# Channel mixers by seven half-size products in place of eight, in float16

**Profiler page.** How to read it: one execution, slowest core, us unless ns; L and a number is a source line. 1 busy time by engine, 2 the same in 40 slices (tenths; PEclk the granted TensorE clock), 3 DMA queues, 4 the chain that set the end, 5 groups by cost and what they waited for, 6 DMA issues and landing times.

```text
span 5301.4 us, 78538 instructions; the slowest of 8 cores (5293.2 to 5301.4 us)
## 1 busy us (share of the span) xinstructions
PE 5062.0 (95%) x33556; PEld 3296.7 (62%) x33556; DVE 1630.0 (31%) x3157; ACT 631.5 (12%) x1098; POOL 811.2 (15%) x724
## 2 busy tenths in 40 slices
PE   6999999986989999999999999999999899999997
PEld 4666666654656666666556666666665566666654
DVE  4222222325322222223532222233442222222244
ACT  2000000223120000003210000011002100000122
POOL 0111111110111111111211111111111111111111
PEclk8999999997999999999999999999999999999998
DMA  6777777663767777776757777776776677777765
GB/s 111 68 72 76 74 74 74 66 64 29 68 65 76 72 76 74 75 72 62 73 57 75 74 76 72 76 71 68 75 74 64 68 74 74 75 74 75 73 61 105
DMA packets 1405100, 381.71 MB, mean 72 GB/s; under 512 B 1398808, under 2 KB 1402300, under 8 KB 1402496
## 3 DMA queue, kind: packets, MB, share of 16 engines
q0 software_dynamic: 1395968, 354.46, 70.1%
q1 hardware_dynamic: 8788, 22.22, 1.2%
HBM read 722.24 MB, written 8.95 MB: 138 GB/s over the span
## 4 chain that ended last, share of the span: by engine, by line
PE 93%; DVE 3%; ACT 1%; DMA 1%; issue 1%; SPq 0%; DVEq 0%; ACTq 0%
PE bank_u L370 88%; PE bank_u L360 1%; PE bank_u L342 1%; DVE sig_u L550 1%; DVE buf_u L716 1%; DMA x_tok_u<-xin 1%; DMA ptok_u<-pin 0%; DVE st_u L665 0%; PE bank_u L402 0%; PE bank_u L397 0%; PE bank_u L966 0%; DVE yo_u L990 0%; PE bank_u L283 0%; PE bank_u L454 0%; ACT fjunk_u L976 0%
## 5 line engine op out<-in xcount | busy, mean ns | idle before, releaser
L370 PE MATMUL bank_u<-xn_u,wsl_u 128*128 128x348 bf16 (+1 forms) x21888 | 3283.9, 311 | 21.1 <-DVE sig_u L550 16.1
L370 PEld LDWEIGHTS bank_u<-xn_u,wsl_u 128*128 128x128 bf16 x21888 | 2135.3, 98 | 1165.9 <-issue 31.4
L370 PE MATMUL bank_u<-buf_u,wsl_u 128*128 128x348 bf16 (+1 forms) x9456 | 1429.4, 311 | 7.4 <-DVE buf_u L798 4.2
L370 PEld LDWEIGHTS bank_u<-buf_u,wsl_u 128*128 128x128 bf16 x9456 | 924.2, 98 | 508.4 <-issue 8.2
L503 ACT ACTIVATE sg_u<-sg_u 128x1042 f32<-128x1042 f32 x176 | 188.7, 1072 | 3137.5 <-DVE sg_u L496 3137.5
L511 DVE TENSOR_TENSOR ut_u<-bank_u,rstdF_u 128x348 f32<-128x348 f32 x528 | 241.4, 513 | 1028.8 <-PE bank_u L370 1022.9
L468 DVE SCALAR_TENSOR_TENSOR h_u<-bank_u,h_u 128x348 f32<-128x348 f32 (+1 forms) x576 | 263.3, 513 | 954.1 <-PE bank_u L370 909.6
L496 DVE TENSOR_TENSOR sg_u<-bank_u,rstdF_u 128x348 f32<-128x348 f32 x528 | 241.4, 513 | 797.8 <-PE bank_u L370 771.5
L325 POOL DMA_DIRECT2D wsl_u<-ffn_w_up x176 | 200.9, 1142 | 1223.9 <-PE bank_u L370 1060.3
L325 POOL DMA_DIRECT2D wsl_u<-ffn_w_down x192 | 221.4, 1153 | 1078.2 <-PE bank_u L370 745.8
L325 POOL DMA_DIRECT2D wsl_u<-ffn_w_gate x176 | 201.1, 1143 | 1030.8 <-PE bank_u L370 973.7
(11 more groups left out here) (119 smaller groups left out, 1290.7 us busy)
## 6 DMA issues: line engine op xcount, KB each, us to landing
wsl_u<-ffn_w_gate POOLq DMA_DIRECT2D x176, 512.0 KB, 6.8
wsl_u<-ffn_w_up POOLq DMA_DIRECT2D x176, 512.0 KB, 6.8
wsl_u<-ffn_w_down POOLq DMA_DIRECT2D x128, 480.0 KB, 6.5
wsl_u<-ffn_w_down POOLq DMA_DIRECT2D x64, 448.0 KB, 6.1
wsl_u<-c_w_in POOLq DMA_DIRECT2D x48, 512.0 KB, 6.6
wsl_u<-a_w_in POOLq DMA_DIRECT2D x32, 512.0 KB, 6.9
wsl_u<-ple_w_gate POOLq DMA_DIRECT2D x32, 512.0 KB, 6.8
x_tok_u<-xin SPq DMA_DIRECT2D x8, 1024.0 KB, 13.5
```

The costliest lines, as they stand in the source:

```text
L370: last = nc.tensor.matmul(pset[ti][:, 0:tn], lhsT=ws[:, k, :], rhs=rhs_fn(k, t0, tn), start=(k == 0), stop=(k == nk - 1))
```

**Starting point.**

| | before |
|---|---|
| time, median of 3 (lowest, highest) | 5302.95 us (5300.82, 5768.13) |
| the profiled execution: its time, its span on the slowest core | 5302.41 us, 5301.4 us |
| TensorE (PE) busy | 5062.0 us, 95%, 33,556 products |
| TensorE weight loads (PEld) busy | 3296.7 us, 62% |
| VectorE (DVE) busy | 1630.0 us, 31% |
| ScalarE (ACT) busy | 631.5 us, 12% |
| GpSimd (POOL) busy | 811.2 us, 15% |
| software DMA queue | 354.46 MB, 70.1% of 16 engines' span |
| chain of work that ended last | PE 93%, DVE 3%, ACT 1%, DMA 1%, issue 1% |
| granted TensorE clock, mean per core | 0.973 to 0.975 of full speed |

**Computes.**

```python
def _swiglu(x, w_gate, w_up, w_down):
    return (jax.nn.silu(x @ w_gate) * (x @ w_up)) @ w_down
...
for i in range(DEPTH):
    h = h + 0.5 * _swiglu(_rmsnorm(h, W['ffn1_norm'][i]), W['ffn1_w_gate'][i], W['ffn1_w_up'][i], W['ffn1_w_down'][i])
    a = _rmsnorm(h, W['mix_norm'][i])
    ...
    h = h + m
    h = h + 0.5 * _swiglu(_rmsnorm(h, W['ffn2_norm'][i]), W['ffn2_w_gate'][i], W['ffn2_w_up'][i], W['ffn2_w_down'][i])
    gate = jax.nn.sigmoid(_rmsnorm(h, W['ple_norm'][i]) @ W['ple_w_gate'][i])
    h = h + gate * (p[i] @ W['ple_w_proj'][i])
y = _rmsnorm(h, W['final_norm'])
```

**Change tried.** Tokens are padded to 1044 and halved to 522 (`NH`), again cut in two accumulator banks of 261 columns (`NS`). In the channel mixers each weight is taken as a two by two grid of 128-column blocks, and a `unit` (256 hidden or output columns) makes its four quarter results from seven products in place of eight (Strassen's scheme in a form that shares sums). Sums of weight blocks are made on VectorE (`prep_weights`), sums of token operands on VectorE as the operand is made (`make_xt`, at the start partly on GpSimd), and the quarters are put together from accumulators and ScalarE copies. Operands of the mixers are float16, scaled by the row factor of the norm before. The pieces are five (8, 8, 8, 10 and 10 blocks), a down unit contracts 4 or 5 block pairs, and four accumulator slots of two banks rotate. Mixer weights lie in memory as whole blocks. Weights of the stage behind a mixer are loaded only once the mixer's plan has ended. Buffers have fixed addresses with no barriers between stages, and waits follow the addresses. Inputs and outputs are feature-major, with no transposes of them in the kernel.

```diff
-PIECES = [(0, 15), (15, 30), (30, 44)]
...
+NH = TH // 2
+NS = NH // 2
...
+PIECES = [(0, 8), (8, 16), (16, 24), (24, 34), (34, 44)]
+KP = 8
...
+SCRATCH = 4096
...
+                t = view("wsl", [16, 128], BF16, SLOT[s])
+                src = wd[name][l].rearrange("(k p) c -> p k c", p=128)[:, k0:k0 + nk, c0:c0 + 128]
+                dst, key = t[:, 0:nk, :], ("wl", s)
...
+                s = (2, 0, 1)[n % 3]
+                t = view("raw", [4, nk, 128], F16, RAW[s])
+                if kind == "d":
+                    f0, d = j
+                    src = bass.AP(wd[nm, "d", l].tensor, f0 * 128 * D + d * nk * 512 * 128, [[nk * 512, 128], [1, nk * 512]])
+                else:
+                    src = wd[nm, kind, l][j]
+                dst, key = t[:].rearrange("p a k c -> p (a k c)"), ("wr", s)
...
+            S.dma("pool", [], [dst], key, lambda: nc.gpsimd.dma_start(out=dst, in_=src))
...
+        def wpump(upto):
+            while wst["issued"] < min(len(plan), upto + 1):
+                i = wst["issued"]
+                if i > 0 and plan[wst["used"]][0] != plan[i][0] and not (plan[i][0] == "ffn" and plan[i - 1][0] == "std"):
                     return
+                wissue()
...
+        def make_xt(i, eng="dve"):
+            kind, g, xo = nst["spec"]
+            c0, c1 = 2 * i, 2 * i + 1
...
+            def hs(out, c, n):
+                if eng == "pool":
+                    tt(eng, out, hg[c - c0][:, n * NH:(n + 1) * NH], sF[:, n * NH:(n + 1) * NH], ALU.mult)
+                    return
+                stt(eng, out, h[:, c, n * NH:(n + 1) * NH], gcol(g, c), sF[:, n * NH:(n + 1) * NH], ALU.mult, ALU.mult,
+                    more=[gcol(g, c)])
+            hs(xo[:, 0, i, :], c0, 0)
+            hs(xo[:, 1, i, :], c1, 0)
+            hs(tmp[:], c0, 1)
+            hs(xo[:, 2, i, :], c1, 1)
+            tt(eng, xo[:, 4, i, :], tmp[:], xo[:, 0, i, :], ALU.subtract)
+            tt(eng, xo[:, 5, i, :], xo[:, 2, i, :], xo[:, 4, i, :], ALU.subtract)
+            tt(eng, xo[:, 6, i, :], xo[:, 2, i, :], tmp[:], ALU.subtract)
+            tt(eng, xo[:, 3, i, :], xo[:, 1, i, :], xo[:, 5, i, :], ALU.subtract)
...
+        def h_final(d, xn_eng="act"):
+            if nst["spec"] is None:
+                return
+            norm_sq(d)
+            if nst["spec"][0] == "std":
+                make_xn(d, xn_eng)
+            elif nst["spec"][0] == "ffn" and d % 2 == 1:
+                make_xt(d // 2)
...
+        def cap():
+            tsc("pool", sqc[:], sqc[:], 1.0 / SMAX, ALU.max)
+            tsc("pool", sF[:], rstdF[:], SMAX, ALU.min)
...
+        def product(lhs, rhs, s, nk, start, ks=None, each=False):
+            ks = list(range(nk)) if ks is None else ks
+            def emit(sub):
+                last = None
+                for k in sub:
+                    for a in range(2):
+                        last = nc.tensor.matmul(ps[:, 2 * s + a, 0:NS], lhsT=lhs[:, k, :], rhs=rhs[:, k, a * NS:(a + 1) * NS],
+                                                start=(start and k == 0), stop=(k == nk - 1),
+                                                skip_group_check=not start)
+                return last
...
+        def prep_weights(i):
...
+            a11, a12, a21, a22 = (fl(raw[:, q]) for q in range(4))
+            s1, s2, s4 = (fl(nw[:, q, 0:nk]) for q in range(3))
+            tt("dve", s1, a21, a22, ALU.add)
+            tt("dve", s2, s1, a11, ALU.subtract)
+            tt("dve", a21, a11, a21, ALU.subtract)
+            tt("dve", s4, a12, s2, ALU.subtract)
+            fst["nw"][i] = nw
...
+        def unit(ent, rhs, evac, first=False, joint=False, prep_next=True):
...
+            L = {1: raw[:, 0], 2: raw[:, 1], 7: raw[:, 2], 4: raw[:, 3], 5: nw[:, 0], 6: nw[:, 1], 3: nw[:, 2]}
+            R = {1: rhs[:, 0], 2: rhs[:, 1], 3: rhs[:, 2], 4: rhs[:, 3], 5: rhs[:, 4], 6: rhs[:, 5], 7: rhs[:, 6]}
...
+                product(L[1], R[1], X, nk, True)
+                copy(t1, X)
+                stats_step()
+                product(L[5], R[5], Y, nk, True)
+                copy(t5, Y)
+                stats_step()
+                if prev is not None:
+                    prev()
+                    stats_step()
+                W = None
+            wst["used"] += 1
+            wpump(i + 2)
+            tU = tnew()
+            product(L[6], R[6], X, nk, False)
+            copy(tU, X)
+            stats_step()
+            if W is None:
+                W = take()
+                product(L[2], R[2], W, nk, True)
+                stats_step()
+            evac(0, t1, slot_ap(W))
+            fst["free"].append(W)
+            if prep_next and i + 1 < len(plan) and plan[i + 1][0] == "ffn":
+                prep_weights(i + 1)
+            product(L[3], R[3], Y, nk, False)
+            stats_step()
+            evac(1, tU, slot_ap(Y))
+            fst["free"].append(Y)
+            product(L[7], R[7], X, nk, False)
+            stats_step()
+            evac(3, t5, slot_ap(X))
+            def last_product():
+                product(L[4], R[4], X, nk, False)
+                evac(2, None, slot_ap(X))
+                fst["free"].append(X)
+            fst["prev"] = last_product
+            place_of.pop(i)
+        def ffn(nm, l, xo, ho):
...
+            def evac_gate(q, t, psl):
+                mi, ni = quarter[q]
+                if t is None:
+                    flush()
+                    t = tnew()
+                    tt("dve", halves(t), psl, h2(rn(ni)), ALU.mult)
+                else:
+                    tt("dve", halves(t), psl, halves(t), ALU.add)
+                    flush()
+                    tt("dve", t[:], t[:], rn(ni), ALU.mult)
+                act(t[:], t[:], AF.Silu)
+                fst["defer"].append(lambda: stt("dve", sgr[:, mi, ni * NH:(ni + 1) * NH], t[:], 0.5, rn(ni), ALU.mult, ALU.mult))
...
+            def evac_up(jj):
+                def evac(q, t, psl):
+                    mi, ni = quarter[q]
+                    dst = {0: ho[:, 0, jj, :], 1: b12[:], 2: ho[:, 1, jj, :], 3: ho[:, 2, jj, :]}[q]
+                    sg = sgr[:, mi, ni * NH:(ni + 1) * NH]
+                    if t is None:
+                        flush()
+                        tt("dve", h2(dst), psl, h2(sg), ALU.mult)
+                    else:
+                        tt("dve", halves(t), psl, halves(t), ALU.add)
+                        flush()
+                        tt("dve", dst, t[:], sg, ALU.mult)
+                    if q == 1:
+                        tt("dve", ho[:, 4, jj, :], b12[:], ho[:, 0, jj, :], ALU.subtract)
+                    elif q == 3:
+                        tt("dve", ho[:, 5, jj, :], ho[:, 2, jj, :], ho[:, 4, jj, :], ALU.subtract)
+                        tt("dve", ho[:, 6, jj, :], ho[:, 2, jj, :], b12[:], ALU.subtract)
+                    elif q == 2:
+                        tt("dve", ho[:, 3, jj, :], ho[:, 1, jj, :], ho[:, 5, jj, :], ALU.subtract)
+                return evac
...
+            def evac_down(d2, final):
+                def evac(q, t, psl):
+                    mi, ni = quarter[q]
+                    d = 2 * d2 + mi
+                    hh = h[:, d, ni * NH:(ni + 1) * NH]
+                    if t is None:
+                        tt("dve", h2(hh), psl, h2(hh), ALU.add)
+                    else:
+                        tt("dve", halves(t), psl, halves(t), ALU.add)
+                        tt("dve", hh, t[:], hh, ALU.add)
+                    if final and ((mi == 0 and q == 1) or (mi == 1 and q == 2)):
...
+            start = True
+            for f0, f1 in PIECES:
+                final = f1 == NF
+                for j in range(f0 // 2, f1 // 2):
+                    unit(("ffn", nm, "g", l, KP, j), xo, evac_gate, first=start)
+                    start = False
+                    unit(("ffn", nm, "u", l, KP, j), xo, evac_up(j - f0 // 2))
+                for d2 in range(NCH // 2):
+                    if d2 == 0:
+                        flush()
+                    if final:
+                        fst["mode3"] = True
+                        nst["sq"] = sqs_ffn
+                    unit(("ffn", nm, "d", l, (f1 - f0) // 2, (f0, d2)), ho, evac_down(d2, final), joint=(d2 == 0))
...
+            load(("x", c), h[:, c, :], xin[c])
...
+        nst["spec"] = ("std", G_FFN1, None)
+        norm_finish()
+        nst["spec"] = ("ffn", G_FFN1, X0)
+        for i in range(KP):
+            make_xt(i, "dve" if i < 6 else "pool")
...
+                stt("dve", yo[c][:], h[:, c, :], gcol(G_FIN, c), rstdF[:], ALU.mult, ALU.mult, more=[gcol(G_FIN, c)])
+            store(("o", "y", c), y_out[c], yo[c][:])
...
+def pair_blocks(w):
+    k, m = w.shape
+    a = w.reshape(k // 256, 2, 128, m // 256, 2, 128)
+    return np.ascontiguousarray(a.transpose(3, 2, 4, 1, 0, 5)).reshape(m // 256, 128, -1)
```

**Predicted.** The prediction took TensorE to bound the kernel inside the channel mixers. From 5303 us it took 436 for products, added 75 for down units and 35 for joins, and took 25 for start and end: about 4950 us, range 4860 to 5090.

**Outcome.** Change in run time: +2.2%.

The changed kernel is slower, by 1.9 to 2.4%: against the kernel before, its time has the ratio 1.0217 (95% interval 1.019 to 1.0244; whether it is more than 2% isn't settled), 5414.32 us in the profiled execution, beside 5302.41 us.

The account below looks back on a forecast made before the run.

Parts of the forecast that it names:

- The saving in products: Channel mixers on TensorE: 25,344 products taking 3771 us become 29,568 of 261 columns at 112.6 ns, 3330 us; about 436 us saved.
- VectorE's prices: Mixers on VectorE: 0.70 us per 522-column operation; a 1024-column float16 weight sum between 0.15 and 1.24 us, the middle taken.
- The step that failed: Down units over four pairs: VectorE 7.5 us against TensorE 6.3; 96 units lose up to 115 us, 75 added.
- the spare accumulator: Down units over four pairs: an extra accumulator should absorb part of the up to 115 us loss, leaving 75 us.
- gate and up units: Mixers: VectorE's 11.4 us per gate unit and 10.3 per up unit lie under TensorE's 12.6, so no loss was added.
- The start: Start and end of the kernel: transposes go, sixteen scaled chunks must be combined before the first mixer; 25 us less.
- Joins: Four joins behind mixers: weights of the next stage no longer start loading under a mixer; 35 us added.
- The rival that was named: Mixers: float16 sums cost 1.24 us, more pairs serialize, time stays near 5300 us; chances 0.06 within 2%, 0.04 slower.

Follow-up runs that it names:

- run 485: Not a follow-up run: the words say that TensorE had run 485 products, transposes counted, by 127 us in the kernel before.

**Why the prediction was wrong.**

It forecast 4950 us (4860 to 5090) and the kernel took 5414 in the profiled execution, 2.17% more than before by the ratio.

**The main cause.** The seven-product scheme did save TensorE's work, and the order of work on VectorE, ScalarE and TensorE, each of which took its own instructions in the order of the program in these traces, gave back more than all of it as waiting. With the weight sums only moved ahead of a unit's first evacuation, the same work took 5123.6 us; with the norm's statistics products also put one unit later, 5042.5 us, 4.9% faster than the kernel before. So 372 us of span (5413.3 to 5041.4) were the order's, of the 464 by which the forecast missed. Of these, 281 us are less waiting of TensorE (712.8 to 432.0) and 91 less busy time for the same 37,432 products (4700.5 to 4609.4), at a granted clock of 0.966 in the one and 0.978 in the other. The other 92 us no run takes apart.

**The saving in products: the mechanism and the price nearly right, the saving smaller.** The forecast took 112.6 ns for a 261-column product, with the weight load hidden. In a down unit, eight follow each other in 0.91 us (250.54 to 251.45 in the trace), so 114 ns. But the mixers' products kept TensorE busy for 3805.5 us before and 3491.8 after, 314 less where 436 was forecast (3771 less 3330 is 441, a slip of 5 in the forecast); with both changes of order it was 3420.3, so 385 less. The change in all of TensorE's busy time, 361.5 us, holds other products too, such as the transposes that went.

**VectorE's prices: right.** The 522-column operation was put at 0.70 us and took 0.697. A float16 weight sum of 1024 columns was taken as the middle of 0.15 and 1.24 us, 0.70, and took 0.69 to 0.70; one of 512 columns 0.42. That's 0.27 us for 512 more columns, half the 1.05 ns a column of float32. The Trainium skill ("VectorE: DVE Perf Modes", the perf-mode tier table) gives a two-operand operation on bfloat16 data in SBUF twice the rate of float32 data there; this trace agrees, with float16 (0.70 us for 1024 columns of float16, 1.25 for 1044 of float32).

**The step that failed.** The forecast said that a down unit over four pairs has 7.5 us of VectorE against 6.3 of TensorE, becomes VectorE's, and that the spare accumulator should absorb part, so 75 us. It compared the sums of two engines' busy times, as if they ran side by side. The unit took 8.22 us with 6.2 of VectorE's work in it: VectorE had less to do than forecast, and the unit lasted longer. The last product of a unit may start only when VectorE has read its accumulator; the weight sums for the next unit stood ahead of that read; and the product stands ahead of the two whose end VectorE awaits before it goes on. So the two engines take turns, 3.0 and 5.1 us. By the code a spare accumulator doesn't help, as the product that waits adds to the one accumulator that isn't yet free to be written; that was not tried. The down stages came to 1497.6 us, where the forecast's figures give 1185 (96 units of 6.3 us, 64 over five pairs of 7.9 by its price of a product, and the 75). Removing the sums altogether took 370 us off the span, and moving them took 291 to 313, so most of their price was their place and not their work.

**Terms that weren't in the sum.** First, the last down units of each mixer also make the next norm's squares and statistics. TensorE's statistics products stood ahead of squares that ScalarE had yet to make, a wait of 136 us; in the second mixer eight such units took 105.4 us, where eight regular ones over as many pairs took 73.5. With these products one unit later alone, the span fell by 91 us, to 5322.4. Second, gate and up units were taken as TensorE's, for their 11.4 and 10.3 us of VectorE lie under 12.6; with the sums moved, their stages still gained 114 us (2457.1 to 2343.3), so they had waited too.

**The start was forecast with the wrong sign.** The forecast counted 25 us less for start and end. TensorE's first mixer product came at 74.8 us before and at 88.6 after, and the first piece's gate and up units then took 144.1 us, where those of the other mixers took 116 to 118. By 127 us TensorE had run 485 products (transposes counted) before and 80 after. The trace shows a row: inputs until 67 us, a reciprocal of 6.7 us, two GpSimd operations of 2.9 us for the scale, then the combination of operands, in which TensorE's longest wait is 12.1 us, for a pair made on GpSimd. None of this was tried by itself.

**Joins.** The 35 us for weights that no longer load ahead came out at 17.4 (waits of 8.0, 6.3 and 3.1 us); the load of the per-layer embedding took 25.9 us of waiting instead, and the first weight sums of a mixer another 18.6 (three waits, the longest 7.0 us); the forecast had named neither.

**The rival that was named** (float16 sums at 1.24 us, VectorE full, 5300 us) had the end nearly right and the reason wrong: the sums were cheap and VectorE wasn't full. It got 0.04 and 0.06 of the chances, because the forecast asked only whether VectorE's work fits and not in which order it is released.

**What to carry to other kernels.**

When a change cuts the work of the engine that sets the end and hands more, smaller steps to the others, don't compare busy times: follow one unit round its loop, from a wait of the first engine through everything that stands ahead of its release in the other's order, and add those up. Work for the next unit belongs where the engine idles anyway, ahead of the evacuation that it would wait for, and not between two evacuations. A consumer that stands in an in-order queue just behind its producer on another engine (here the statistics products) should be put a whole step later, with buffers for it.

**What the runs showed that wasn't expected.**

While GpSimd worked at the same time, VectorE's float16 sums took more than twice as long. Timeline of the changed kernel at the start, where GpSimd makes operands:

```profile
111.08 1.77 DVE L308 TENSOR_TENSOR nw_v<-raw_v 128x1024 f16<-128x1024 f16 x1
112.26 1.73 POOL L308 TENSOR_TENSOR xt_v<-hg_v,sF_v 128x522 f16<-128x522 f32 x1
112.95 1.59 DVE L308 TENSOR_TENSOR nw_v<-nw_v,raw_v 128x1024 f16<-128x1024 f16 x1
113.95 1.73 POOL L308 TENSOR_TENSOR xop_v<-hg_v,sF_v 128x522 f16<-128x522 f32 x1
114.46 1.77 DVE L308 TENSOR_TENSOR raw_v<-raw_v 128x1024 f16<-128x1024 f16 x1
```

Each of these sums is 1.59 to 1.77 us long, and the ends alternate with GpSimd's: the two seem to take turns. In the whole trace six sums of this size overlap an arithmetic operation of GpSimd, and they took 1.48 to 1.77 us; the other 698 took 0.68 to 0.69. The Trainium skill ("SBUF — State Buffer", "Who interferes with whom") says that a VectorE instruction with two SBUF inputs contends with a GpSimd instruction that reads SBUF, as its second input comes through a read interface that the two share. The trace agrees in that the operations are long together and begin by turns; no run here took GpSimd's work away.
